# Moving a head's outputs, squares, sums and rounding later into the next head of the first branch's scan

## The edit

In the scan of head `u`, everything that belongs to head `u - 1` is put later. On TensorE the output products go from behind the first slab (`s == 1`) to behind the first pair of levels (`s == 2`), and the sum of squares from behind the second slab (`s == 3`) to ahead of the next pair of levels (`s == 4`). On ScalarE the squares go to the end of part 1, the scaling into part 2 behind the copy of the values, the rounding into part 3. On VectorE the rest of the squares goes to the end of part 1, the normed and gated output behind the merges of part 2, the low part behind the first merge of part 3.

```diff
@@ TensorE, hg_half
+                if s == 4 and before:
+                    hg_sum(u - 1)
                 if s in (2, 4, 6):
                     hg_level(s - 1, u)
                     hg_level(s, u)
-                if s == 1 and before:
+                if s == 2 and before:
                     hg_out(u - 1, 1 - p)
-                elif s == 3 and before:
-                    hg_sum(u - 1)
                 elif s == 4:
@@ ScalarE, hg_part
                 elif part == 1:
-                    if before:
-                        hg_square(u - 1)
                     hg_keep(2, u)
                     ...
                     if not start:
                         hg_keep(3, u)
+                    if before:
+                        hg_square(u - 1)
                 elif part == 2:
-                    if before:
-                        hg_rms(u - 1)
                     ...
                     A(vt[:, :], b4[:, :], ACT.Copy).then_inc(S["hg_v"], 1)
+                    if before:
+                        hg_rms(u - 1)
                     ...
                     hg_keep(5, u)
+                else:
+                    hg_keep(6, u)
                     if before:
                         hg_hi(u - 1)
-                else:
-                    hg_keep(6, u)
@@ VectorE, hg_part
                     hg_update(2, u)
-                    if before:
-                        hg_sum_rest(u - 1)
                     ...
                     hg_merge(0, u, p)
                     hg_merge(2, u, p)
+                    if before:
+                        hg_sum_rest(u - 1)
                 elif part == 2:
                     ...
-                    if before:
-                        hg_y(u - 1, U2)
                     hg_update(5, u)
                     hg_merge(3, u, p)
                     hg_merge(4, u, p)
+                    if before:
+                        hg_y(u - 1, U2)
                     ...
+                    hg_merge(5, u, p)
                     if before:
                         hg_lo(u - 1)
-                    hg_merge(5, u, p)
                     hg_merge(6, u, p)
```

## The program it belongs to

```python
def step(state, inp):                       # hgrn2_scan, one chunk
    qc, lfc, kc, vc = inp
    b = jnp.cumsum(lfc, axis=1)
    diff = b[:, :, None] - b[:, None, :]
    decay = jnp.exp(jnp.where(tri[None, :, :, None, None], diff, NEG_BIG))
    attn = jnp.einsum('bthd,btshd->bhts', qc, decay * kc[:, None])
    o_intra = jnp.einsum('bhts,bshv->bthv', attn, vc)
    o_inter = jnp.einsum('bthd,bhdv->bthv', qc * jnp.exp(b), state)
    ...
y_hg = rmsnorm(o_hg, hg_norm_g) * silu(hg_g)      # then y_hg @ w_br_hg
```

## The kernel as it stood

| | us |
|---|---|
| time, median of 3 | 1514.83 |
| the profiled execution's own time | 1514.99 |
| its span in the profile | 1513.2 |
| TensorE products (PE) busy | 1505.8 |
| VectorE (DVE) busy | 840.6 |
| ScalarE (ACT) busy | 741.1 |
| GpSimd (POOL) busy | 652.2 |

### Its profile

The page is one execution under the profiler, slowest core; times in us unless marked ns, Lnnn a source line. Parts: engine busy times, 40 slices in busy tenths (PEclk is TensorE's granted clock), DMA queues, the critical chain, the costliest instruction groups (busy, mean ns, idle before and its releaser), DMA issues.

```text
span 1513.2 us, 20918 instructions
## 1 busy us (share of the span) xinstructions
PE 1505.8 (100%) x7150; PEld 1233.0 (81%) x7150; DVE 840.6 (56%) x1420; ACT 741.1 (49%) x1177; POOL 652.2 (43%) x503
## 2 busy tenths in 40 slices
PE   9999999999999999999999999999999999999999
PEld 7888888888888888888888888888888887777777
DVE  6988878442347731777633445555552335756861
ACT  7667765424346432566653444444443344545551
POOL 2434333444544454433344444444455554334432
PEclk9999999999999999999999999999999999999999
DMA  7222222233322332233333323333333342222212
GB/s 261 71 70 83 71 70 71 97 97 119 120 84 70 115 109 97 86 109 98 111 111 98 97 91 94 96 96 98 95 102 107 110 139 93 84 95 94 82 60 96
DMA packets 40423, 149.31 MB, mean 99 GB/s; under 512 B 4416, under 2 KB 4928, under 8 KB 39200
## 3 DMA queue, kind: packets, MB, share of 16 engines
q1 hardware_dynamic: 37488, 134.89, 27.8%
q10 hardware_dynamic: 2864, 13.45, 2.4%
HBM read 146.14 MB, written 2.18 MB: 98 GB/s over the span
## 4 chain that ended last, share of the span: by engine, by line
PE 95%; DVE 1%; ACT 0%; issue 0%; DVEq 0%
PE bank L534 26%; PE bank L537 26%; PE bank L538 26%; PE bank L737 3%; PE bank L1012 3%; PE bank L619 1%; PE bank L755 1%; PE bank L931 1%; PE bank L912 1%; PE bank L921 1%; PE bank L677 0%; PE bank L1003 0%; PE bank L679 0%; PE bank L663 0%; PE bank L711 0%; PE bank L710 0%
## 5 line engine op out<-in xcount | busy, mean ns | idle before, releaser
L470 POOL TENSOR_TENSOR wl<-raw,wh 128x512 fp32r<-128x512 f32 x482 | 636.1, 1341 | 840.7 <-ACT wh L1055 818.6
L534 PE MATMUL bank<-yh,wh 128*128 128x512 f32 x864 | 340.5, 394 | 1.7 <-ACT yh L1090 1.1
L537 PE MATMUL bank<-yl,wh 128*128 128x512 f32 x864 | 336.6, 390 | 0.4 <-DVE yl L1757 0.4
L538 PE MATMUL bank<-yh,wl 128*128 128x512 f32 x864 | 336.5, 389 | 0.0
L1055 ACT ACTIVATE wh<-raw 128x1024 fp32r<-128x1024 f32 x241 | 252.6, 1050 | 128.1 <-DMA raw<-slabs 128.0
L534 PE MATMUL bank<-hh,wh 128*128 128x512 f32 x768 | 304.7, 397 | 0.1
L538 PE MATMUL bank<-hh,wl 128*128 128x512 f32 x768 | 299.5, 390 | 0.0
L537 PE MATMUL bank<-hl,wh 128*128 128x512 f32 x768 | 299.1, 390 | 0.0
L534 PEld LDWEIGHTS bank<-yh,wh 128*128 128x128 f32 x864 | 162.2, 188 | 42.6 <-issue 8.2
L537 PEld LDWEIGHTS bank<-yl,wh 128*128 128x128 f32 x864 | 162.4, 188 | 33.8 <-DVE yl L1757 1.1
L538 PEld LDWEIGHTS bank<-yh,wl 128*128 128x128 f32 x864 | 162.2, 188 | 33.7
(11 more groups left out here) (369 smaller groups left out, 2034.7 us busy)
## 6 DMA issues: line engine op xcount, KB each, us to landing
raw<-slabs SPq DMA_DIRECT2D x245, 512.0 KB, 3.4
xT<-row_scratch ACTq DMA_DIRECT2D x6, 1024.0 KB, 5.3
xs<-x SPq DMA_DIRECT2D x2, 1024.0 KB, 12.1
xT<-xt ACTq DMA_DIRECT2D x2, 1024.0 KB, 7.4
wb<-bias_scratch ACTq DMA_DIRECT2D x1, 1792.0 KB, 8.2
wb<-bias_scratch ACTq DMA_DIRECT2D x2, 896.0 KB, 4.4
xT<-xt SPq DMA_DIRECT2D x2, 512.0 KB, 6.1
xT<-xt SPq DMA_DIRECT2D x1, 1024.0 KB, 8.5
```

Source lines behind the costliest of these rows:

```text
L470: pool.tensor_tensor(slab(wl, i, half), slab(raw, i, half), slab(wh, i, half).bitcast(F32), ALU.subtract).then_inc(S["slab_split"], 1)
L534: mm(bank[:, :], wh[:, s, b, :], xh, start=first and i == 0, stop=False)
L537: mm(bank[:, :], wh[:, s, b, :], xl, start=False, stop=False)
L538: ins = mm(bank[:, :], wl[:, s, b, :], xh, start=False, stop=last and i == len(order) - 1)
```

## Expected

TensorE was taken to set the time, busy 1505.8 of 1513.2 us. One return to the slab saved per head gave 1514.83 - 0.5 = 1514.3 us, range 1513.0 to 1515.3 us.

## On the chip

Change in run time: +0.77%.

The changed kernel takes 1526.47 us (median; 1525.75 to 1527.59) against 1514.84 us before in the same comparison: ratio 1.0077, 95% interval 1.0065 to 1.0089. It is 11.6 us slower. The profiled execution took 1526.04 us, its span is 1524.3 us, 11.1 us longer.

The account below looks back on a forecast made before the run.

Parts of the forecast that it names:

- The failed step: In the scan, VectorE and ScalarE only do the same operations in another order; no cost was entered for this.
- TensorE's few listed waits: Longest single waits on other engines named in the scan: 0.9 and 0.5 us, once each, so little waiting to win.
- the risk in the late sum of squares: Sum ahead of levels three and four: operands needed by about 194.8, ready near 193.0, some 1.8 us before the levels.
- The gain: TensorE's return from output products to the slab, paid once instead of twice per head: 7 x 0.07 = 0.5 us saved.
- The forecast's other 0.5 us: TensorE's 0.5 us wait for the merged tile might fall away too, making the gain 1.0 us.
- The stated way to slower: ScalarE or VectorE reaches the sum's operands 2.8 us late; TensorE waits 1 us in seven heads, 7 us: 1521.8 us.

## Review

### Why the prediction was wrong

**The main cause** is the place of ScalarE's scaling of the previous head. A head's levels are numbered 0 to 6, and before VectorE may change the keys for the next level (its update) ScalarE has to copy them. Behind the copy of the values, the scaling delays ScalarE's copy for level five by 1.17 us; this delays VectorE's updates of levels five and six, and TensorE's transposes of the keys wait for the latter. With the scaling alone put early again the changed kernel took 1518.42 instead of 1526.47 us: 8.1 of the 11.6 us. The rest was measured apart. With output, low part and rounding late but the scaling early and TensorE's products in place, the kernel before took 1517.65 instead of 1515.05 us: 2.6 us. With scaling, output, low part and rounding late and TensorE's products in place it took 1525.43 us, 1.0 us under the changed kernel. Taken off in this order, 8.1, 2.6 and 1.0 make 11.7 us.

The costs do not add in every order: with the scaling alone put late the kernel before took 1534.62 us, 19.6 us more. In its trace VectorE's output, still at its early place, waits for the scaling (4.78 us idle in one head), and TensorE's granted clock falls in some heads. Once the scaling is late, having output, low part and rounding late too is the better choice.

**The failed step was to put the new order on ScalarE and VectorE at nothing.** The forecast took TensorE's few listed waits, rightly, as a sign that there was little waiting to win, and then reasoned that VectorE and ScalarE "only do the same operations in another order". No wait listed means only that each operand came in time, not by how much. Update six ended at 202.32 in the trace before, and the transposes that need it started at 202.73: 0.41 us in a head of 28.8 us. Even where TensorE waits, 0.23 us pass from the end of update six to the first transpose (210.32 to 210.55 in the trace after), so only 0.18 us could be lost for free. VectorE's own part from the copy for level five to the end of update six grew by 0.38 us: the output stands in it with 1.72 us and the forget gate took 0.96 us more, while the two passes of update six gained 2.2 us by running at 0.41 instead of 1.5 us each, and 0.1 us was won between the passes. 1.17 + 0.38 - 0.18 = 1.37 us, which is what the middle heads lost each. That the net is only 0.38 us is luck: the update came to lie behind a GpSimd pass instead of beside it, which the forecast had not looked at.

**The check went to the wrong operand.** The forecast saw the risk in the late sum of squares and gave it 1.8 us to spare. (By its own numbers that is the distance to 194.8; to the start of the levels, which it names, it is 2.0 us.) The forecast held here: the sum never waited, with 1.3 us to spare, although the rest of the squares took 1.48 us instead of the 0.7 expected (a GpSimd pass ran beside it, from 197.86 to 200.86). What stood behind the sum, scaling and output, was not followed to its next reader on TensorE.

**The gain was real and small.** With the output products directly behind a pair of levels, TensorE goes back to its slab once less per head, which was priced at 0.07 us. Between heads three and six the changed kernel needs 30.16 us per head ((210.55 - 120.08) / 3), the kernel with the late tail but TensorE's old order 30.22 us ((210.05 - 119.40) / 3): 0.06 us saved (the two differ in the place of the sum and the squares too). The forecast's other 0.5 us, the wait for a merged tile, lies in the first head, which the change does not touch, and stayed at 0.45 us.

**The move on TensorE brought one cost of its own.** In the second head the outputs used to fill the time until VectorE freed a bank; with them gone from there TensorE waits (timeline of the changed kernel):

```profile
69.10 0.47 PE L534 MATMUL bank<-hh,wh 128*128 128x512 f32 x1 [1.02 <-DVE unit L1821]
```

The changed kernel (1526.47 us) is 1.0 us over the one with the tail alone late (1525.43 us), whose trace has no such wait.

**The last head loses 2.2 us** (from 28.80 to 30.97 us between its transposes and those of the head before). There ScalarE's copy of the next branch's slab waits for the previous head's output, and its copies for level six stand behind (changed kernel):

```profile
268.30 0.60 ACT L1138 ACTIVATE unit<-bank 128x512 f32<-128x512 f32 x1 [2.77 <-DVE hgm L2048]
...
270.25 0.68 PE L619 MATMUL bank<-hgq,hgk 128*128 128x128 f32 x4 [1.17 <-issue]
271.53 0.55 PE L657 MATMUL bank<-con,hg 128*128 128x128 f32 x3 [0.60 <-DVE hg L1972]
```

With output, low part and rounding late but the scaling early, the last head takes 30.11 us, so 1.3 of the 2.2 us come without the late scaling.

**The stated way to slower had the right form, but the wrong place and too small a size.** It named 1 us in seven heads, 7 us in all, through operands of the sum; the runs show 1.2 to 1.4 us per head through the transposes of the keys, 1.1 us more in the second head and 0.8 us more in the last, 11.6 us in all.

What stays open: the 2.6 us of output, low part and rounding late were measured together, and no run separates them. Nor was an order found that keeps the outputs late at no cost: putting update six ahead of the output moved the wait to the state products and made the time 1533.02 us.

### What to carry to other kernels

On an engine that works in order, moving work later delays everything that now stands behind it: follow each moved operation not only to its own reader but to the next operand that its engine makes for the bottleneck, and read the slack as the distance from that operand's end to the reader's start. A bottleneck engine that lists no waits says nothing about that distance; here it was 0.41 us in a head of 28.8 us, and 0.18 us of it was free. Work that can run while its engine waits anyway belongs into that wait: the scaling ahead of the copy of the values, instead of behind it, was worth 8 us in the changed kernel.

### What the runs showed of the hardware

The same VectorE pass took very different times, depending on whether a GpSimd pass ran beside it. Update six's passes (128x256) took 1.52 and 1.51 us before, from 199.36 on, while GpSimd formed a slab's low part, and 0.41 us each in the changed kernel, behind it; the forget gate's pass (L1800) took 0.55 us before and 1.50 us after. GpSimd's passes in the two traces:

```profile
199.30 2.73 POOL L470 TENSOR_TENSOR wl<-raw,wh 128x512 fp32r<-128x512 f32 x2 [6.63 <-ACT wh L1055]
```

```profile
206.39 2.98 POOL L470 TENSOR_TENSOR wl<-raw,wh 128x512 fp32r<-128x512 f32 x2 [5.54 <-ACT wh L1055]
```

Over the eight heads of both traces, the key passes of all updates (L1972, 128x256) that met no GpSimd pass took 0.41 to 0.43 us (86 of them), and those that met one 1.06 to 1.52 us (26). No run changed GpSimd's passes alone. The output's first passes (L2044, L2045), which read a bank, took 0.48 us each at the start of the second stretch shown, as long as without GpSimd. The Trainium skill, page "SBUF — State Buffer", section "Who interferes with whom", says that a VectorE instruction with two inputs in SBUF shares a read port with GpSimd's reads and that one of the two then blocks, while one with at most one such input (outside certain modes) does not contend; these traces agree, with 1.5 against 0.4 us for passes with two inputs and 0.48 us for those with one. L1800 has one such input and took 1.50 us all the same; whether it ran in one of those modes no trace here shows. So a reordering can gain or lose more than a microsecond per head by what comes to lie beside a GpSimd pass.

In the kernel with the scaling alone late, the granted clock fell in some heads. By stretch (us, then busy times of PE, PEld, DVE, ACT and POOL with their instructions, PEclk, DMA share, GB/s):

```profile
58.90:90.00 31.10, 29.02 (x154) 24.72 (x154) 26.39 (x59) 20.91 (x38) 13.54 (x10) 1.00 0.21 68
90.00:122.90 32.90, 30.60 (x153) 25.84 (x153) 21.59 (x55) 20.33 (x38) 10.77 (x8) 0.95 0.22 65
122.90:154.30 31.40, 29.01 (x153) 24.72 (x153) 23.69 (x54) 20.22 (x38) 11.23 (x8) 1.00 0.21 68
```

Right behind a wait of 2.08 us that ended at 90.00, products of 512 columns started 0.43 us apart until 93.66, and 0.23 us apart from 94.03 on; the granted clock was 0.50 from 91 to 93 us and 1.00 from 94 us on, so it was at the lower of its two levels (1.2 of 2.4 GHz). That head took 1.5 us more than the next. It did not follow every such wait: the one of 2.31 us that ended at 122.91 left the clock at 1.00. So a wait of TensorE can cost more than its own length; the trace does not show which ones do.
